# Four products straight into TensorE: the turn-back of an S5 recurrence without VectorE's sum

**Profiler page.** How to read it: one execution, slowest core, us unless ns; L and a number is a source line. 1 busy time by engine, 2 the same in 40 slices (tenths; PEclk the granted TensorE clock), 3 DMA queues, 4 the chain that set the end, 5 groups by cost and what they waited for, 6 DMA issues and landing times.

```text
span 1758.7 us, 24645 instructions
## 1 busy us (share of the span) xinstructions
PE 1695.3 (96%) x9660; PEld 1450.4 (82%) x9660; DVE 1471.3 (84%) x1680; ACT 1093.0 (62%) x1153; POOL 161.3 (9%) x192
## 2 busy tenths in 40 slices
PE   7977999999999999899999999999999999999996
PEld 7967897999999889678888888888888888888785
DVE  7998857695579785669989999898899899898898
ACT  5423344434343544357787787877777777877774
POOL 1000001991004000000000000000000000000100
PEclk9999999999999999889999999999999999999999
DMA  9534454656654554369999999999999999999995
GB/s 329 161 113 144 151 180 151 226 180 195 188 156 139 174 192 171 105 209 375 370 379 369 362 373 375 369 361 378 378 355 377 376 370 356 380 378 361 398 359 220
DMA packets 171356, 491.72 MB, mean 280 GB/s; under 512 B 15089, under 2 KB 17153, under 8 KB 171105
## 3 DMA queue, kind: packets, MB, share of 16 engines
q1 hardware_dynamic: 165200, 468.25, 73.9%
q0 software_dynamic: 5616, 19.73, 3.1%
q10 hardware_dynamic: 416, 2.10, 0.3%
HBM read 484.25 MB, written 5.77 MB: 279 GB/s over the span
## 4 chain that ended last, share of the span: by engine, by line
PE 83%; DVE 8%; ACT 1%; issue 1%; DMA 1%; DVEq 0%; ACTq 0%
PE ps L1951 35%; PE ps L1956 17%; PE ps L1582 5%; PE ps L1583 5%; PE ps L1587 5%; PE ps L1600 3%; PE ps L1601 3%; PE ps L1605 3%; DVE w_lo L843 2%; PE ps L1941 1%; PE ps L1813 1%; PE ps L1791 1%; DVE wave L1001 1%; DVE tiny L1066 1%; DMA raw<-in_moe_w 1%
## 5 line engine op out<-in xcount | busy, mean ns | idle before, releaser
L843 DVE TENSOR_TENSOR w_lo<-raw,w_hi 128x1024 fp32r<-128x1024 f32 x889 | 1086.1, 1250 | 216.7 <-ACT w_hi L579 126.0
L781 ACT ACTIVATE w_hi<-raw 128x1024 fp32r<-128x1024 f32 x672 | 701.1, 1060 | 149.2 <-PE ps L1956 137.9
L1951 PE MATMUL ps<-w_hi,xe 128*128 128x512 f32 x1792 | 495.0, 398 | 0.2 <-ACT w_hi L781 0.2
L1951 PEld LDWEIGHTS ps<-w_hi,xe 128*128 128x128 f32 x1792 | 334.4, 188 | 78.7 <-ACT w_hi L781 0.7
L579 ACT ACTIVATE w_hi<-raw 128x1024 fp32r<-128x1024 f32 x217 | 228.7, 1059 | 267.8 <-PE ps L1587 157.0
L1956 PE MATMUL ps<-w_lo,xe 128*128 128x512 f32 x896 | 282.6, 396 | 0.3 <-DVE w_lo L843 0.2
L1582 PE MATMUL ps<-xs,w_hi 128*128 128x256 f32 x1024 | 255.8, 287 | 13.0 <-ACT w_hi L579 8.8
L1583 PE MATMUL ps<-xs,w_hi 128*128 128x256 f32 x1024 | 252.9, 284 | 0.0
L1951 PE MATMUL ps<-w_hi,het 128*128 128x512 f32 x896 | 248.7, 399 | 0.0
L1582 PEld LDWEIGHTS ps<-xs,w_hi 128*128 128x128 f32 x1024 | 197.9, 193 | 15.7 <-DVE xs L860 7.3
L1956 PEld LDWEIGHTS ps<-w_lo,xe 128*128 128x128 f32 x896 | 168.1, 188 | 42.8 <-DVE w_lo L843 2.5
(11 more groups left out here) (388 smaller groups left out, 1571.5 us busy)
## 6 DMA issues: line engine op xcount, KB each, us to landing
raw<-in_moe_w SPq DMA_DIRECT2D x675, 512.0 KB, 5.5
raw<-in_ffn_w SPq DMA_DIRECT2D x66, 512.0 KB, 4.2
raw<-in_w_in SPq DMA_DIRECT2D x48, 512.0 KB, 4.1
raw<-in_xa_wv SPq DMA_DIRECT2D x16, 512.0 KB, 3.8
raw<-in_xa_wk SPq DMA_DIRECT2D x16, 512.0 KB, 3.7
raw<-in_w_out SPq DMA_DIRECT2D x16, 512.0 KB, 3.8
raw<-in_xa_wq SPq DMA_DIRECT2D x16, 512.0 KB, 4.4
raw<-in_xa_wo SPq DMA_DIRECT2D x16, 512.0 KB, 5.0
```

Source lines behind the costliest of these rows:

```text
L781: nc.scalar.activation(w_hi[:, m % SPLIT, :], raw[:, m % RAW, :], ACT.Copy).then_inc(hi_ready, 1)
L843: tt(w_lo[:, n % SPLIT, :], raw[:, n % RAW, :], w_hi[:, n % SPLIT, :].bitcast(F32), ALU.subtract).then_inc(lo_ready, 1)
L1951: mm(ps[:, banks + h_, :], x(k0 + i), wh[:, i, 512 * h_:512 * h_ + 512], start=(first_ and i == 0 and x is x_hi), stop=False, skip_group_c ...
```

**Starting point.**

| what | value |
|---|---|
| profiled execution, its own time / its span | 1760.54 us / 1758.7 us |
| TensorE matmul busy, whole span | 1695.3 us (96%) |
| VectorE busy, whole span | 1471.3 us (84%) |
| L843 (low part of the weights, VectorE), mean of one | 1250 ns, x889 |
| L1690, quads of layer 0 to layer 1 | starts from 109.7 to 596.5 us |
| L1007, turn-back with the cosine, median of 8 | 1218 ns (128x1024) |
| L1016 and L1017, the join, median of 8 each | 684 ns (128x512) |

**Task.**

```python
# h = lam * h_before + bu, complex, for each of 32 groups x 64 states, over 256 tokens
_, _, h_re, h_im = lax.associative_scan(_complex_affine_combine, (a_seq_re, a_seq_im, bu_re, bu_im), axis=1)
y = (jnp.einsum('bsgp,gcp->bsgc', h_re, c_re) - jnp.einsum('bsgp,gcp->bsgc', h_im, c_im))
```

**Patch.** VectorE no longer forms h. It writes the cosine products of w (`back_c`) and the sine products (`back_s`, the real half with a minus sign) to one of two pairs of buffers, in `wave` or `prod`. TensorE multiplies each of the four products with its part of c and sums them in PSUM: 32 matmuls for a quad where there were 16. The sine product of 128x1024 becomes two instructions of 128x512. The join's slots are gone, and TensorE's wait now follows the turn-back, whose slot in layer 0 and 1 was mostly one before the join's.

```diff
@@ -394,8 +394,8 @@
         b_pow = [b_t[:, :, :, :], spare[:, 512:1536].rearrange("p (r q s) -> p r q s", r=2, q=KS)]
         sums = [spare[:, 1536:1536 + PAD + T], sum_second[:, :]]
         w_v, spin_v = [wave[:, 1024 * i:1024 * i + 1024].rearrange("p (j r n) -> p j r n", j=4, r=2) for i in range(2)]
-        h_buf = [wave[:, 1024 * i:1024 * i + 1024].rearrange("p (j r n) -> p j r n", j=4, r=2) for i in (2, 3)]
-        back_c, back_s = [prod[:, 1024 * i:1024 * i + 1024].rearrange("p (j r n) -> p j r n", j=4, r=2) for i in range(2)]
+        turned_back = [[half[:, 1024 * i:1024 * i + 1024].rearrange("p (j r n) -> p j r n", j=4, r=2) for i in range(2)]
+                       for half in (wave[:, 2048:4096], prod[:, :])]
         u_v = u_sb[:, :, :].rearrange("p f (r n) -> p f r n", r=2)
         y_v = u_pool[:, :, PAD:PAD + T]
         sil_v = wave[:, 0:2048].rearrange("p (b f t) -> p b f t", b=2, f=4)
@@ -414,7 +414,6 @@
         ROTATE_AT = [[7, 12, 16, 20], [1, 6, 11, 16]]
         SCAN_AT = [[(8, 8), (13, 13), (17, 17), (21, 21)], [(2, 3), (7, 8), (12, 13), (17, 18)]]
         BACK_AT = [[9, 14, 18, 22], [4, 9, 14, 19]]
-        JOIN_AT = [[10, 15, 19, 22], [5, 10, 15, 20]]
         Y_AT = [[12, 16, 20, 23], [6, 11, 16, 21]]
 
         def ssm_units(l):
@@ -1004,17 +1003,13 @@
 
                 settle()
                 cos, sin = [table[:, k, 4 * q:4 * q + 4, :].unsqueeze(2).broadcast_to([P, 4, 2, BLOCKS]) for k in range(2)]
-                add(tt(back_c, w_v, cos, ALU.mult))
-                add(tt(back_s, w_v, sin, ALU.mult))
-
-            def join(l, q):
-
-                settle()
                 if q >= 2:
                     dve.wait_ge(y_summed, QUADS * l + q - 1)
-                h = h_buf[q % 2]
-                add(tt(h[:, :, 0, :], back_c[:, :, 0, :], back_s[:, :, 1, :], ALU.add))
-                tt(h[:, :, 1, :], back_c[:, :, 1, :], back_s[:, :, 0, :], ALU.subtract).then_inc(h_ready, 1)
+                back_c, back_s = turned_back[q % 2]
+                add(tt(back_c, w_v, cos, ALU.mult))
+                add(tt(back_s[:, :, 1, :], w_v[:, :, 1, :], sin[:, :, 0, :], ALU.mult))
+                stt(back_s[:, :, 0, :], w_v[:, :, 0, :], -1.0, sin[:, :, 0, :], ALU.mult, ALU.mult).then_inc(h_ready, 1)
+                dve.wait_ge(h_ready, QUADS * l + q + 1)
 
             def all_window_means():
 
@@ -1055,8 +1050,6 @@
                             scan(l, q, half)
                     if i == BACK_AT[l][q]:
                         rotate_back(l, q)
-                    if i == JOIN_AT[l][q]:
-                        join(l, q)
 
             def layer_norm(i, sources, tensor, released=None, scaled=True):
 
@@ -1682,18 +1675,17 @@
                 if q == 0:
                     pe.wait_ge(c1_ready, l + 1)
                 pe.wait_ge(h_ready, n + 1)
-                h = h_buf[q % 2]
+                back_c, back_s = turned_back[q % 2]
                 c0 = T * (q % 2)
-                for s in range(2):
-                    for r in range(4):
-                        rows, cols = slice(32 * r, 32 * r + 32), slice(P * q + 32 * r, P * q + 32 * r + 32)
-                        mm(ps[rows, 6 + q // 2, c0 + 1:c0 + BLOCKS], c_t[:, 2 + s, cols], h[:, r, s, 0:BLOCKS - 1],
-                           start=False, stop=(s == 1), skip_group_check=True)
-                for s in range(2):
-                    for r in range(4):
-                        rows, cols = slice(32 * r, 32 * r + 32), slice(P * q + 32 * r, P * q + 32 * r + 32)
-                        last = mm(ps[rows, 6 + q // 2, c0 + BLOCKS:c0 + T], c_t[:, s, cols], h[:, r, s, :],
-                                  start=False, stop=(s == 1), skip_group_check=True)
+                for first_, power, n0 in ((BLOCKS + 0, 0, 0), (1, 2, 1)):
+                    width = BLOCKS - n0
+                    for s in range(2):
+                        for turned, part in ((back_c, s), (back_s, 1 - s)):
+                            for r in range(4):
+                                rows, cols = slice(32 * r, 32 * r + 32), slice(P * q + 32 * r, P * q + 32 * r + 32)
+                                last = mm(ps[rows, 6 + q // 2, c0 + first_:c0 + first_ + width], c_t[:, power + s, cols],
+                                          turned[:, r, part, 0:width], start=False,
+                                          stop=(s == 1 and part == 0), skip_group_check=True)
                 last.then_inc(y_summed, 1)
 
             def ssm_step(l, i):
```

**Forecast.** The prediction took VectorE to set the pace in layer 0 and a full TensorE in layer 1. About -4 us and +3 us summed to about -1 us, giving 1764 us, range 1757 to 1772 us.

**Effect.** Run time stayed within half a per cent, up by 0.26%.

The changed kernel takes 1766.74 us, the median of 20 runs (1762.51 to 1769.87); the kernel before takes 1761.12 us in 20 runs (1758.63 to 1768.19). The ratio is 1.0026 with a 95% interval of [1.0018, 1.0034]: 0.26%, or 4.6 us (3.2 to 6.0 us), slower; the two medians lie 5.6 us apart, inside that interval. The profiled execution of after took 1766.64 us, with a span of 1764.6 us.

A forecast was written before the change was run, and what follows sets the result against it.

The forecast's parts named there:

- a layer 0 that ends 4 us earlier: Layer 0: -4.4 us of VectorE work, +1.0 us for the last quad's products, -0.5 us of cold matmuls, about -4 us.
- Layer 1, +3 us forecast: Layer 1: four quads' added products on a full TensorE, +4.0 us, less about 1 us for the first two.
- The price of doubling: TensorE's output products: taking twice as many was to add 1.0 us a quad.
- 1 us of relief for the first two quads: Layer 1, first two quads: about 1 us off the added cost, VectorE being as full as TensorE there.
- The join's price, 1.1 us a quad net: VectorE, each quad: the join's 1.20 us saved, less 0.1 us allowed for the sine product in two halves.
- VectorE's chain in layer 0 shortens by 4.4 us: Layer 0, where VectorE sets the pace: four quads relieved of 1.1 us each, about 4.4 us in all.
- The shorter longest wait: Layer 0: a shorter longest TensorE wait, 7.3 us before, may spare cold matmuls behind it, counted as 0.5 us.
- strongest way to a slower kernel: TensorE full in layer 0 too, eight quads paying 1.0 us, half the relief: about 1772 us; slower by over 0.5%: 0.08.

**Why the prediction was wrong.**

The main cause of the measured loss is TensorE's doubled output products in layer 1, where TensorE is full: +3.38 us of a measured +4.6 us (0.26% of 1761 us). With the change in layer 1 alone layer 1 took 3.38 us longer, and so it did when the kernel before simply took each product twice with VectorE's work left as it was. With VectorE's join gone and no product added (the products with the sine left out of the output), layer 1 gained 0.13 us.

That cost was forecast, at +3 us. The step that failed is the other one: a VectorE chain 4.4 us shorter in layer 0, and with it a layer 0 that ends 4 us earlier. Layer 0 ended 1.22 us later in the profiled run. With the change in layer 0 alone it ended 1.12 us earlier in the profiled run, and the kernel's ratio was 1.0010 [0.9997, 1.0022] in 12 runs, where 4 us would be 0.998.

The forecast was 1764 us, made from 1765.95 us as the time before and a sum of about -1 us, and put 1 us lower than these two give. The measured 1766.74 us is 2.7 us from it, but that closeness is luck: the time before, a median of three runs, stood 4.8 us above the 1761.12 us of 20 runs, and the sum had the wrong sign. Step by step:

- **Layer 1, +3 us forecast, +3.38 us measured.** The mechanism was right: a full TensorE pays for each matmul. The price of doubling was put at 1.0 us a quad, as long as the single products take, and was 0.85 us (3.38 / 4). From their first start to the next unit's first matmul the products of layer 1's last quad took 1.0 us before (596.20 to 597.20 us) and 1.88 us after (599.62 to 601.50 us): a part of the time does not double. Set against it was 1 us of relief for the first two quads, since VectorE was as full as TensorE there (19.79 and 19.87 of 20 us). None of it came. The chain of waits of the kernel before even runs through VectorE's join and splits up to 560.9 us (start, us, what):

```profile
558.56 1.14 DVE w_lo L843
559.70 0.60 DVE wave L1016
560.30 0.61 DVE wave L1017
...
560.95 0.64 PE ps L1690 x16
```

  but a chain can pass through an engine at whose end TensorE waits for next to nothing, from 540 to 602 us 0.3 us in all, and that in its weight loads:

```profile
PEld ps L1690 <- DVE wave L1017: 0.3, 1, 0.3
```

  After the change the chain of the same stretch, 535 to 605 us, has TensorE alone:

```profile
by line: PE ps L1575 22.2%; PE ps L1580 21.2%; PE ps L1576 20.6%; PE ps L1686 10.7%; PE ps L1668 9.8%; PE ps L1593 4.6%; PE ps L1594 4.3%; PE ps L1598 4.0%; PE ps L1741 2.5%; issue 0.2%
```

- **The join's price, 1.1 us a quad net, was nearly right.** From the start of the cosine product to the split behind it, the second quad's turn-back took 2.27 us before (126.18 to 128.45 us) and 2.45 us after (124.97 to 127.42 us), 0.18 us more where 0.1 was allowed; the net relief is 1.0 us a quad. After the first quad VectorE indeed stood 1.0 us earlier (the gap to before went from -0.21 to -1.22 us).

- **"VectorE's chain in layer 0 shortens by 4.4 us": this step failed.** VectorE's work shortened by about 4 us, the layer did not. By the starts of the weight units the profiled run gained 1.0 us at the first quad, lost 1.1 us by the third (doubled products, part of them at half clock), gained 1.1 us with the last join, paid 0.8 us for the last quad's doubled products (1.2 us, of which 0.4 us came back at once), and lost 1.5 us behind it: +1.22 us in all. The middle quads gave nothing: TensorE had only 1.0 and 0.8 us of waiting ahead of their outputs, and the forecast spent these waits twice, once as the time that the relief saves and once as the room for the doubled products (this is argued from their lengths, no run shows it apart from the clock). Then VectorE waited 1.34 and 1.59 us for ScalarE, and ScalarE for TensorE. With the change in layer 0 alone, in a run with a fuller clock there, the two middle quads gave 0.4 us together, and VectorE stood 2.6 us earlier before the last quad's outputs, still not 4.4 us; these outputs then cost 1.45 us.

- **The shorter longest wait spared nothing.** It was to save 0.5 us of cold matmuls (matmuls at the lower clock), a term for which the forecast gave no row. The longest wait went from 7.3 to 6.0 us, and the granted clock was 0.83 from 150 to 170 us in both kernels; the mean clock of the changed kernel's 20 runs was 0.984, as it was in 58 runs of the kernel before. In the profiled run more half-clock time came in elsewhere: from 90 to 190 us 20.8 us after against 13.6 us before. Behind the layer's last wait it fell on the path. The windows of 3 us of the kernel after:

```profile
175.00:178.00 3.00, 2.91 (x16) 2.91 (x17) 2.89 (x5) 0.00 (x0) 0.00 (x0) 0.64 0.49 181
178.00:181.00 3.00, 3.00 (x23) 3.00 (x22) 0.10 (x1) 1.06 (x1) 0.00 (x0) 0.79 0.56 171
```

and of the kernel before:

```profile
175.00:178.00 3.00, 2.43 (x20) 2.44 (x21) 2.93 (x5) 0.28 (x1) 0.00 (x0) 1.00 0.50 192
178.00:181.00 3.00, 3.00 (x27) 3.00 (x27) 1.55 (x2) 1.06 (x1) 0.00 (x0) 1.00 0.49 128
```

  TensorE had waited 2.8 us just ahead of it in both kernels. ScalarE's rounding of one unit came 0.48 us early at 173.72 us and that of the next 1.01 us late, 1.5 us for one fall of the clock. It waited for TensorE, in the kernel before and in the kernel after:

```profile
178.80 1.06 ACT L579 ACTIVATE w_hi<-raw 128x1024 fp32r<-128x1024 f32 x1 [3.52 <-PE ps L1587]
```

```profile
179.81 1.06 ACT L578 ACTIVATE w_hi<-raw 128x1024 fp32r<-128x1024 f32 x1 [5.01 <-PE ps L1580]
```

  Keeping TensorE at work changes what the relief is worth. With the join gone and no product added the kernel took 1763.81 us, a ratio of 1.0007 [0.9995, 1.0018] to the kernel before; with 41 matmuls added in TensorE's waits it took 1759.54 us, 0.9985 [0.9974, 0.9996]. The same added matmuls in the kernel before, where VectorE sets the pace, gave 1763.28 us, no gain. Mean clocks fit (0.982 without the added matmuls, 0.986 with them), but the gain is 2.6 us against the kernel before, so the clock explains the lost 4 us in part; how they divide between the clock and TensorE's own work stays open.

- **What the strongest way to a slower kernel got right.** It named a TensorE that becomes full in layer 0, with all eight quads paying and only half of the relief arriving, at 1772 us. That TensorE took over is what the trace shows from 130 to 150 us (19.93 of 20 us). The size was too large: the kernel took 1766.74 us. The doubled products with the join left in place took as much, 1766.69 us.

The Trainium skill, TensorE: Matmul & The Clock Gate, Part 1, says that the default state of TensorE's clock is the throttled one and that activity releases it, with two levels. The trace agrees: the falls in layer 0 follow waits, and the level is half the full one (1.00 from 178 to 181 us before, 0.50 from 161 to 164 us, inside its longest wait). The same part of the Trainium skill says that the count of cold matmuls of one kernel varies from run to run; here layer 0 with the instructions of the kernel before took 1.7 us more in one run than in another, with a clock of 0.74 against 0.92 from 110 to 130 us.

One part stays open: in several profiled runs, the changed kernel's too, about 1 us more is lost late in the expert stage (+1.02 us between 1594 and 1741 us), where no instruction differs. It comes and goes (+0.31 us with the change in layer 1 alone, +1.42 us with it in layer 0 alone), so it is not laid to the change.

**What to carry to other kernels.**

Moving work from a second engine to TensorE costs its full length wherever TensorE is full: here 16 more small matmuls took 0.85 us, and the 1.0 us that VectorE saved for it was worth nothing there (0.13 us in the layer). The fact that the chain of waits runs through an engine isn't enough to expect a gain from relieving it; look at how long the fuller engine really waits at each handover, and take no more than that as the gain. A wait can be spent once: as room for added work or as time saved. And where TensorE's waits are a few us long, the relief of the engine that it waits for can change the length and place of these waits and with it the clock: take a gain of some us there as uncertain. Here the relief was worth nothing measurable by itself and 0.15% with matmuls added in the waits.

**What the runs showed of the hardware.**

- The output products use 32 columns of the array, and several run at once: 16 records take 0.64 us, while each takes 0.27 us, and in a group of 64 they start 0.027 us apart (1.95 us less one record's 0.27 us, over 63 steps), while full-width matmuls of 256 columns start 0.12 us apart, which is 0.06 us for 128 columns. The Trainium skill, TensorEngine Tiling (Array Packing), Tiling Modes, says that different tiles can load weights and multiply in parallel. The trace agrees that they overlap; one such block of the kernel after, in layer 1:

```profile
562.62 0.64 PE L1686 MATMUL ps<-prod,c_t 128*32 128x128 f32 x16
```

  and a whole quad, with the next unit's first matmul:

```profile
599.62 1.95 PE L1686 MATMUL ps<-prod,c_t 128*32 128x128 f32 x64
601.50 0.50 PE L1593 MATMUL ps<-w_hi,ms 128*128 128x512 f32 x1
```

  and the same place in the kernel before:

```profile
596.20 0.64 PE L1690 MATMUL ps<-wave,c_t 128*32 128x127 f32 x16
596.65 0.62 PE L1695 MATMUL ps<-wave,c_t 128*32 128x128 f32 x16
597.20 0.50 PE L1600 MATMUL ps<-w_hi,ms 128*128 128x512 f32 x1
```

- What a fall of TensorE's clock costs hangs on the engine that sets the pace: taking half clock in layer 0 from 13.6 us down to 3.6 us moved the kernel with the join, where VectorE leads, by -0.14 us there, and one more fall behind the last quad, where TensorE leads, cost 1.5 us.
- The runs of one and the same kernel go with the clock: of 58 runs of the kernel before, 11 with a mean granted clock of 0.982 or less took 1765.3 us on average, 21 with 0.985 or more took 1760.1 us.
- The late loss of about 1 us in the expert stage (up to 1.56 us), without any change in the instructions, and the spread of 1758.16 to 1766.57 us over the runs of the kernel before mean that a change of 0.1 to 0.3% cannot be read from the spans of single traces of this kernel. It takes many runs, and the drift stage by stage.
